# A top-k search's 512-key count moves from VectorE to ScalarE in a one-core decoder step

## The diff under test

The list of arrays that ScalarE counts gets index 0 (tile 3, 512 keys), and VectorE's list loses it. A table of constants that turns ScalarE's sums of signs into counts follows the list; nothing else differs.

```diff
--- before.py
+++ after.py
@@ -54,8 +54,8 @@
 SC_S = sum((j + 1) * P for j in TILES)
 SC_N = SC_S + NK
 NTOP = len(TILES) + 1
-ACT_TOP = [4, 3, 1]
-DVE_TOP = [5, 2, 0]
+ACT_TOP = [4, 3, 1, 0]
+DVE_TOP = [5, 2]
```

## What the kernel has to compute

```python
score = jnp.einsum('bqhs,bqh->bqs', jax.nn.relu(s), wi.astype(jnp.float32)) * IDX_SCALE
score = jnp.where(causal[None], score, -jnp.inf)
_, sel = lax.top_k(score, n_sel)          # n_sel = 256
...
logits = jnp.where(valid[:, None], logits, -jnp.inf)
a = jax.nn.softmax(logits, axis=-1).astype(v.dtype)
```

## Baseline

| | |
|---|---|
| median of 3 runs | 1823.25 us (1820.13 to 1823.48) |
| profiled execution: time, span | 1834.29 us, 1832.6 us |
| TensorE busy | 1663.4 us (91%) |
| VectorE busy | 1126.9 us (61%) |
| ScalarE busy | 685.3 us (37%) |
| counts of the search on VectorE (L1281) | 107.3 us in 105 instructions |
| counts of the search on ScalarE (L1337) | 93.4 us in 93 instructions |

### One profiled run, no edit

The page is one execution under the profiler, slowest core; times in us unless marked ns, Lnnn a source line. Parts: engine busy times, 40 slices in busy tenths (PEclk is TensorE's granted clock), DMA queues, the critical chain, the costliest instruction groups (busy, mean ns, idle before and its releaser), DMA issues.

```text
span 1832.6 us, 26738 instructions
## 1 busy us (share of the span) xinstructions
PE 1663.4 (91%) x9433; PEld 1410.2 (77%) x9433; DVE 1126.9 (61%) x2434; ACT 685.3 (37%) x1273; POOL 214.9 (12%) x360
## 2 busy tenths in 40 slices
PE   6989998897877797989999998899999999999996
PEld 5988898873334353555777788889999999999996
DVE  5466866267798887874455455466555555556845
ACT  5333443343376466232333333242222222222631
POOL 1000000021312221263222001000000000000000
PEclk9999999998988887989999999999999999999998
DMA  5331122241512321423222124112222222222322
GB/s 187 104 110 52 59 76 70 74 145 57 159 53 92 98 89 61 136 62 98 86 84 86 60 89 140 58 61 90 73 69 69 69 79 70 69 69 75 103 69 107
DMA packets 52815, 158.32 MB, mean 86 GB/s; under 512 B 9776, under 2 KB 13872, under 8 KB 52704
## 3 DMA queue, kind: packets, MB, share of 16 engines
q1 hardware_dynamic: 37840, 121.37, 20.0%
q0 software_dynamic: 14864, 35.53, 6.4%
HBM read 147.10 MB, written 9.76 MB: 86 GB/s over the span
## 4 chain that ended last, share of the span: by engine, by line
PE 58%; DVE 10%; issue 8%; ACT 4%; POOLq 1%; POOL 1%; DMA 1%; DVEq 0%; ACTq 0%
PE ps L2044 22%; PE ps L827 16%; PE ps L2226 9%; PE ps L1518 2%; PE ps L1475 2%; DVE junk_b L1281 1%; DVE Pb_b L1754 1%; ACT act_junk L1337 1%; PE ps L1157 1%; PE ps L1546 1%; PE ps L2400 1%; DVE wl L577 1%; ACT wh L570 1%; DVE SC L1189 1%; DVE TN_b L664 1%
## 5 line engine op out<-in xcount | busy, mean ns | idle before, releaser
L577 DVE TENSOR_TENSOR wl<-wr,wh 128x1024 fp32r<-128x1024 f32 x176 | 215.0, 1224 | 284.6 <-ACT wh L570 284.3
L570 ACT ACTIVATE wh<-wr 128x1024 fp32r<-128x1024 f32 x176 | 185.8, 1057 | 432.2 <-PE ps L2044 225.8
L2044 PE MATMUL ps<-xh_b,wh 128*128 128x336 f32 x960 | 306.1, 319 | 7.9 <-DVE xl_b L2057 3.8
L2044 PE MATMUL ps<-xl_b,wh 128*128 128x336 f32 x960 | 306.3, 319 | 0.0
L2044 PE MATMUL ps<-xh_b,wl 128*128 128x336 f32 x960 | 304.6, 317 | 0.0
L2044 PEld LDWEIGHTS ps<-xh_b,wh 128*128 128x128 f32 x960 | 182.3, 190 | 9.4 <-DVE wl L577 4.5
L2044 PEld LDWEIGHTS ps<-xh_b,wl 128*128 128x128 f32 x960 | 182.3, 190 | 0.0
L2044 PEld LDWEIGHTS ps<-xl_b,wh 128*128 128x128 f32 x960 | 182.0, 190 | 0.0
L827 PE MATMUL ps<-x_a,wr 128*128 128x384 f32 x384 | 166.5, 567 | 8.6 <-DVE x_a L1895 5.1
L827 PE MATMUL ps<-xh_a,wh 128*128 128x384 f32 x400 | 141.2, 353 | 12.0 <-DVE xl_a L673 3.8
L1611 ACT ACTIVATE Pb_b<-Pb_b,tiny 128x512 f32<-128x512 f32 (+6 forms) x68 | 65.2, 959 | 209.2 <-DVE tiny L1772 209.2
(11 more groups left out here) (413 smaller groups left out, 3188.0 us busy)
## 6 DMA issues: line engine op xcount, KB each, us to landing
wr<-in_weights SPq DMA_DIRECT2D x212, 512.0 KB, 3.4
pages<-in_d_pages POOLq DMA_DIRECT2D x64, 128.0 KB, 2.4
values<-in_d_pages POOLq DMA_DIRECT2D x64, 128.0 KB, 2.4
pages<-in_c_pages POOLq DMA_DIRECT2D x128, 32.0 KB, 2.1
H<-in_xT SPq DMA_DIRECT2D x8, 336.0 KB, 8.6
H<-in_xT POOLq DMA_DIRECT2D x8, 336.0 KB, 5.4
out_y<-Y_out_b SPq DMA_DIRECT2D x8, 336.0 KB, 2.3
H<-in_xT SPq DMA_DIRECT2D x8, 192.0 KB, 4.9
```

The costliest lines, as they stand in the source:

```text
L570: nc.scalar.activation(wh[:, slot], wr[:, slot], ACT.Copy).then_inc(w_hi, 1)
L577: nc.vector.tensor_tensor(wl[:, slot], wr[:, slot], wh[:, slot].bitcast(f32), ALU.subtract).then_inc(w_lo, 1)
L2044: last = nc.tensor.matmul(bank(first_bank + c)[:, 0:CB], w, x, start=k == 0 and t == 0, stop=k == KC - 1 and t == 2)
```

## Measured

Change in run time: +0.74%.

The change made the kernel slower: 1836.67 us against 1823.17 us (medians of five runs each), a ratio of 1.0074 with a 95% interval of 1.0061 to 1.0086. On the chip of the last experiments it was 1833.61 against 1822.26 us, 1.0058 (1.0041 to 1.0076).

The account below looks back on a forecast made before the run. VectorE looked like the limit of the search stretch. Losses of 6.6 and 2 us against 10 us given back came to about 1.5 us less, in effect a wash: 1822 us predicted, range 1814 to 1831.

Parts of the forecast that it names:

- The prices of the counts: In each of 31 search steps, 512 keys cost VectorE 741 ns and a gap, ScalarE about 0.72 us, 0.82 with the read.
- what the stretch loses reaches the end almost whole: Losses or gains in the search, 500 to 722 us, reach the kernel's end almost whole, since nearly all matmul follows.
- 8 steps, in which VectorE already waited for ScalarE: Search steps straight behind an exponential on ScalarE, with 11.0 us of waits: each gets 0.8 us longer, a 6.6 us loss.
- later copies: Transposed copies behind ScalarE's longer counts come later, and TensorE already waits for those: 2 us lost.
- a dozen steps: Remaining search steps, followed by the next item's maxima, where VectorE rarely waits for logits: 0.8 us back each, about 10 us.
- eight more steps: About eight search steps with only the combining of the two maps between: VectorE's 1 us margin is used up, nothing gained.
- the same 3.3 us per step: Both engines' cost per search step before; with the change VectorE about 2.5 us and ScalarE 4.2.
- The way to the other side: ScalarE limits every search step; only the 8 losses and more waits for transposed copies remain: about 1831 us; slower: 0.30.

Follow-up runs that it names:

- the last experiments: The change timed again, 1833.61 us, and the change with its fourth counts (into a spare column) moved to place 0 of the next item, 1815.12 us; before 1822.26 us.

## Review

### Why the prediction was wrong

The main cause: the count that ScalarE was given stands inside each step, ahead of the copies that TensorE waits for and of the next step's counts, and there nearly all of its time lies on the path. The measure is the stretch of the search, the 15 attention items in which its 31 steps run, from exponential to exponential. With the count taken off VectorE and done nowhere, this stretch took 219.9 us; with it on ScalarE, as the change has it, 241.1 us. That is 21.2 us for 24.6 us of added ScalarE work. Against the 11.2 us that VectorE's relief gives (231.1 to 219.9 us), 10 us are lost.

- **The prices of the counts were right.** 721 ns were measured for 512 keys on ScalarE, where 0.72 us was forecast, and 31 counts left VectorE.
- **That what the stretch loses reaches the end almost whole** held in direction only: with the change, 10 us in the stretch and 11 to 13.5 us in the time; with the count done nowhere, 11.2 us less in the stretch and 7.2 us less in the time. The differences aren't placed; single traces differ by as much outside the search.
- **The step that failed is the room that ScalarE was taken to have.** The forecast let 8 steps, in which VectorE already waited for ScalarE, lose 0.8 us each (6.6 us), took 2 us off for later copies, and let a dozen steps give back 10 us, as if ScalarE had room for a fourth count in those. (With eight more steps that were to lose and gain nothing, that is 28 of the 31.) But by the forecast's own figure the two engines' counts took the same 3.3 us per step, so that VectorE did not wait for ScalarE in a step did not mean that ScalarE had room there: after the change VectorE waited in 20 steps, 36.6 us in all, instead of 8 and 11.0. Nothing was given back: with the count done on both engines the stretch took 237.7 us and the kernel 1833.18 us, and with VectorE then relieved of it, which is the change, 241.1 and 1833.61 us (the kernel before took 1822.3 us beside both). Told from the other side, the fourth count was to cost 8.6 us; once VectorE is relieved it measured 21.2 us, 0.68 us for each of the 31 steps.
- **That relief alone measured near the forecast 10 us is partly luck.** With the count on neither engine the stretch became 11.2 us shorter, but that is with three counts on ScalarE, and the forecast was for a dozen steps with four.
- **The term for later copies, 2 us, left out most of what the count's place costs.** With ScalarE counting four arrays and no step waiting for the fourth, the stretch still took 236.0 us: 16.1 of the 21.2 us come from the place of the count in ScalarE's order, and 5.1 from the step's own wait. With the same 31 counts moved ahead of the exponentials, where ScalarE waits for VectorE's maxima anyway, it took 221.7 us, and the kernel 1815.1 us instead of 1833.6. (In these two kernels the fourth count goes to a spare column and the search doesn't use it.) Which part of the 16.1 us is the copies and which the next step's counts, both of which stand behind the fourth count, was not separated; the waits lean to the copies (TensorE's at the main line of copies went from 12.0 to 19.1 us, VectorE's for ScalarE's counts only from 21.7 to 23.8), but waits aren't shares of the path. Nor was it separated how much of the loss is TensorE's clock: over the stretch its mean granted clock was 0.84 with the change and 0.86 without the count.
- **The way to the other side was named** (ScalarE becomes the limit of the steps, about 1831 us), but with the range ending there and less than a third of the chance.

What misled was the busy share. In the stretch VectorE was busy 198 of 231 us (86%) and ScalarE 144 (62%), so ScalarE seemed to have 87 us free. Of these, 65.2 us stood in front of the exponentials, as waits for VectorE's maxima, and 12.9 us, in 14 pieces, in front of a step's first count, as waits for VectorE's next thresholds (a second trace of the kernel before); little was left behind the counts, where the fourth one went. The Trainium skill, "Perfetto Trace Analysis", section "Identifying the Most-Contended Engine", says to find the bottleneck among these engines by occupancy and to work on the busiest first. This case agrees for the relief alone: 11.2 us of the stretch from taking work off the busiest engine. Where the work should go is another question: handed to the less busy engine inside the step, it lost 10 us, and placed where that engine idles, next to nothing of the relief was lost (221.7 against 219.9 us).

### What to carry to other kernels

Before work is moved to an engine with a low busy share, look in its timeline for where its idle time stands, and put the work there; an engine that is idle 38% of the time can still have little free at the place where the result is asked for. When two engines share a step and both finish at about the same time, the step follows the slower one: relief of one is worth at most the other's margin, and what a load on the other costs depends on how much of it hides under the first. So price the two halves apart (take the work off without doing it; do it on both engines), but don't add them up: here that gave -11.2 and +6.6 us in the stretch, and the two together +10.0.

### What the runs showed that was not expected

The two halves don't add up: -11.2 and +6.6 us would make -4.6, and the change measured +10.0. The same count on ScalarE costs 6.6 us while VectorE does its three (231.1 to 237.7) and 21.2 us when VectorE does two (219.9 to 241.1), most likely because in the first case much of it hides under VectorE's third count.

Nearly half of the change's 10.0 us stands in one item, and not by the fourth count alone. In the second item of tile 6, which holds the last three steps, the time between exponentials went from 18.9 us in the second trace of before to 23.5 after, and to 23.3 without the count on either engine. Outside this item the relief alone gained 15.5 us, and the change lost 5.4 us, as much as the kernel that counts on both engines. There ScalarE waits, ahead of its counts, for the outputs of a pair of samples (after, ScalarE's timeline; then TensorE's):

```profile
713.56 0.38 ACT L1620 ACTIVATE so_rows<-ps 64x256 f32<-64x256 f32 x1 [3.42 <-PE ps L1527]
713.84 1.14 ACT L1337 ACTIVATE act_junk<-SC,tk_b 128x1024 bf16<-128x1024 uint16 x1
```

```profile
698.64 0.69 PE L1550 MATMUL ps<-cst,Pb_b 64*128 64x64 f32 x4 [7.22 <-ACT PT_b L1656]
...
705.40 2.93 PE L827 MATMUL ps<-x_a,wr 128*128 128x384 f32 x4
708.26 4.71 PE L1527 MATMUL ps<-values,PT_b 128*32 128x256 f32 x32
```

In the second trace of before these 32 matmuls took 3.65 us and four dense ones ahead of them 1.56 instead of 2.93. What differs is TensorE's clock. In both kernels TensorE stands still before these matmuls (7.22 us after, 6.37 before) and starts them at a granted clock of 0.50, the 1.2 GHz level. Before, the clock was back at the 2.4 GHz level from 694 us on, some 4 us after the start; after, it stayed at 0.50 for all of the first 20 matmuls. These 20 and then the first 32 behind them (after, then the second trace of before; the second number is the length in us, the third from the end the granted clock):

```profile
698.64:708.26 9.62, 9.62 (x21) 3.95 (x21) 6.96 (x19) 4.70 (x11) 2.71 (x4) 0.50 0.13 41
708.26:712.97 4.71, 4.71 (x35) 2.16 (x36) 2.57 (x6) 1.89 (x4) 0.00 (x0) 0.77 0.01 3
```

```profile
690.12:696.76 6.64, 6.64 (x20) 2.95 (x20) 5.20 (x15) 3.61 (x8) 1.32 (x2) 0.75 0.00 0
696.76:700.41 3.65, 3.65 (x35) 1.85 (x36) 3.51 (x11) 1.28 (x3) 1.40 (x3) 1.00 0.38 101
```

The same work took 14.3 us instead of 10.3, which is 4.0 of the 4.5 us that the item grew. Without the count on either engine the same happened (0.50 for 9.62 us). Why the clock came back later there stays open.
